# An attention and gating layer on eight cores: both heads of a pair in one unit, cast copies in DRAM, cached K transposed by DMA

**Profile.** How to read it: one execution, slowest core, us unless ns; L and a number is a source line. 1 busy time by engine, 2 the same in 40 slices (tenths; PEclk the granted TensorE clock), 3 DMA queues, 4 the chain that set the end, 5 groups by cost and what they waited for, 6 DMA issues and landing times.

```text
span 1215.0 us, 20635 instructions; the slowest of 8 cores (1202.4 to 1215.0 us)
## 1 busy us (share of the span) xinstructions
PE 1021.3 (84%) x6807; PEld 592.2 (49%) x6872; DVE 559.8 (46%) x915; ACT 457.1 (38%) x791; POOL 291.5 (24%) x305
## 2 busy tenths in 40 slices
PE   0459998999999898789999268889897797889996
PEld 0125444555554343345644146667675575644442
DVE  1237322565665601684166325555655454314343
ACT  2225332445453233442122125645555455521211
POOL 1114111222345611231033402423423322100000
PEclk9879999999999999899999669989999999899998
DMA  9777223233352399009800787899988977223332
GB/s 221 138 141 146 76 75 106 77 132 129 124 171 91 67 214 165 3 1 151 137 1 1 90 105 111 135 138 141 141 123 121 144 131 124 61 105 139 139 143 74
DMA packets 134950, 137.63 MB, mean 113 GB/s; under 512 B 42928, under 2 KB 122032, under 8 KB 129424
## 3 DMA queue, kind: packets, MB, share of 16 engines
q0 software_dynamic: 74320, 55.50, 34.9%
q1 hardware_dynamic: 60528, 80.82, 21.8%
HBM read 165.18 MB, written 26.54 MB: 158 GB/s over the span
## 4 chain that ended last, share of the span: by engine, by line
PE 62%; DMA 17%; DVE 7%; issue 7%; ACT 5%; POOL 1%; DVEq 0%; ACTq 0%; SPq 0%; POOLq 0%
PE ps L607 30%; PE ps L741 10%; PE ps L680 5%; DMA arena<-w_in 4%; PE ps L605 4%; PE ps L653 4%; DMA arena<-vscr 3%; PE ps L669 3%; DMA arena<-cv 3%; DMA v_own<-arena 2%; PE ps L591 1%; ACT arena L839 1%; DMA arena<-ck 1%; PE ps L617 1%; DMA arena<-b_s 1%
## 5 line engine op out<-in xcount | busy, mean ns | idle before, releaser
L607 PE MATMUL ps<-arena 128*128 128x512 bf16 (+1 forms) x2122 | 489.9, 385 | 64.9 <-DVE arena L900 32.5
L607 PEld LDWEIGHTS ps<-arena 128*128 128x128 bf16 (+1 forms) x2176 | 210.0, 99 | 311.9 <-issue 82.2
L1120 POOL TENSOR_TENSOR arena<-arena 128x512 f32<-128x512 f32 (+1 forms) x68 | 100.8, 1483 | 324.5 <-ACT arena L783 324.5
L680 PE MATMUL ps<-arena 128*128 128x344 bf16 (+1 forms) x768 | 151.2, 327 | 21.4 <-DMA arena<-w_in 13.3
L839 ACT ACTIVATE arena<-ps 128x512 bf16<-128x512 f32 x160 | 94.5, 593 | 158.0 <-PE ps L653 157.6
L921 DVE TENSOR_TENSOR arena<-arena 128x256 f32<-128x256 f32 (+1 forms) x68 | 68.1, 1001 | 150.2 <-ACT arena L783 149.0
L741 PE MATMUL ps<-arena 128*128 128x512 bf16 (+1 forms) x565 | 125.1, 382 | 5.3 <-DVE arena L1062 4.8
L1017 DVE TENSOR_TENSOR arena<-arena 128x512 bf16<-128x512 bf16 x160 | 76.7, 481 | 106.2 <-ACT arena L839 105.5
L653 PE MATMUL ps<-arena 128*128 128x64 bf16 (+2 forms) x592 | 104.7, 307 | 4.2 <-DVE arena L993 3.4
L680 PEld LDWEIGHTS ps<-arena 128*128 128x128 bf16 x768 | 80.5, 106 | 51.8 <-issue 24.3
L669 PE MATMUL ps<-arena 128*128 128x128 bf16 (+2 forms) x736 | 86.3, 264 | 21.9 <-DMA arena<-vscr 12.4
(11 more groups left out here) (108 smaller groups left out, 984.7 us busy)
## 6 DMA issues: line engine op xcount, KB each, us to landing
arena<-w_in POOLq DMA_DIRECT2D x10, 2048.0 KB, 25.2
arena<-x_halo SPq DMA_DIRECT2D x16, 1024.0 KB, 7.8
arena<-x_own SPq DMA_DIRECT2D x16, 1024.0 KB, 5.4
vscr<-arena SPq DMA_DIRECT2D x48, 192.0 KB, 2.3
arena<-w_in POOLq DMA_DIRECT2D x8, 1024.0 KB, 17.8
arena<-ck POOLq DMA_DIRECT2D x32, 256.0 KB, 8.9
arena<-cv POOLq DMA_DIRECT2D x32, 256.0 KB, 10.9
y_own<-arena SPq DMA_DIRECT2D x8, 1024.0 KB, 4.3
```

What stands on the lines that cost most here:

```text
L607: ins = E.matmul(out=nbank(k)[0:nt, :], lhsT=xnT[:, j, t0:t0 + nt], rhs=W[:, j, :], start=(j == 0), stop=(j == 15))
L680: ins = E.matmul(out=gbank(g), lhsT=WG[w % 3][:, j, cs:cs + 128], rhs=xnT[:, j, t0:t0 + nt], start=(j == 0), stop=(j == 15))
L1120: E.tensor_tensor(out=rt_.rearrange("p (h f) -> p h f", h=8)[0:nt], in0=raw_.rearrange("p (h f) -> p h f", h=8)[0:nt], in1=C, op=ALU.mult) ...
```

**Timings so far.**

| what | value |
|---|---|
| time, median of 3 runs | 1213.01 us (1210.36 to 1220.5) |
| profiled execution, its own time | 1216.86 us |
| its span, slowest core | 1215.0 us (cores 1202.4 to 1215.0) |
| granted TensorE clock, by core | 0.945 to 0.950 |
| busy, share of the span | PE 84%, VectorE 46%, ScalarE 38%, GpSimd 24% |
| DMA | 137.63 MB, mean 113 GB/s |

**Computes.**

```python
z = _rms_norm(x, norm_g) @ w_in
q, k, v, ga, u, vc, gb = jnp.split(z, SPLITS, axis=-1)      # each 1024 columns
q = _rope(q, pos); k = _rope(k, pos)
u = gelu(u); vc = _layer_norm(gelu(vc), ln_g, ln_b)
...
DILATIONS = ((128, 1), (512, 4), (2048, 16))
for window, d in DILATIONS:                                 # keys at distances 0, d, .., window
    s = q @ k.T * HEAD_DIM ** -0.5                          # in the sample also against the cache
    p, lse = _softmax_lse(s, band_mask)
    outs.append(p @ v); lses.append(lse)
oa = _combine(outs, lses)
...
oc = u * (tril(w_s) @ vc + b_s)                             # in chunks of 128 positions
...
a = oa * silu(ga); c = oc * silu(gb)
y = _rms_norm(x + concat([a, c]) @ w_out, final_g)
```

**Change tried.** Attention units take both heads of a pair: twenty units for a pair, with the two heads side by side in one matmul's moving columns, and two accumulators (four banks of PSUM). The gate product keeps one bank; VectorE copies it to SBUF, and the gate's function reads the copy. Of the two accumulators ScalarE copies one and VectorE the other. During the projections the used rows of the cache and all of w_out are cast to bf16 into scratch in DRAM, where they are loaded from later; cached K is loaded transposed by DMA on SyncE's queue, without TensorE's transposes and VectorE's copy of them. Gate and first cache loads are issued at places within the projections. The first eight blocks go through one piece of weights after the other, and later pieces and blocks are asked for at other points; six table buffers become eight, three V store buffers two. Sample steps lie in every second unit.

```diff
-    out = [nat(n, 0) for n in range(4)] + [nat(n, 1) for n in range(4)]
-    out += [nat(n, p) for n in (4, 5) for p in (0, 1)]
-    out += [nat(n, 2) for n in range(6)]
-    out += [nat(n, p) for n in (6, 7) for p in (0, 1, 2)]
-    out += [nat(n, 3) for n in range(8)]
+    out = [nat(n, p) for p in range(4) for n in range(8)]
...
-        if k == 1:
+        if k == 6:
             ev.append(('W', 2))
-        if k == 5:
+        if k == 14:
             ev.append(('W', 3))
...
+        if FIRST_MID <= k < FIRST_MID + 48 and (k - FIRST_MID) % 5 == 0 and (k - FIRST_MID) // 5 < 8:
+            ev.append(('PC', (k - FIRST_MID) // 5))
+        if k == LAST_OF_P[7] + 4:
+            ev.append(('PG', 0))
+        if k == LAST_OF_P[8] + 1:
+            ev.append(('PG', 1))
+        if k == NT - 1:
+            ev.append(('PG', 2))
...
-        ss += [(it, 1), (it, 2), (it, 3)]
+        ss += [(it, 3), (it, 4)]
...
-    ev, pos, gpos, late = [], 2, 0, []
+    ev, pos, gpos, late, made = [], 2, 0, [], 0
     for u in range(160):
-        h, i = u // 10, u % 10
+        h, i = u // 20, u % 20
+        if h >= 1 and i == 0:
+            ev.append(('QZ', h))
         ev.append(('QK', u))
+        if made < len(late) and late[made][0] <= u:
+            ev.append(('GY', late[made][1]))
+            made += 1
...
-        if u % 6 != 5 and pos < len(ss):
+        if u >= 1 and u % 2 == 1 and pos < len(ss):
...
+    kscr = nc.dram_tensor("kscr", [4, 1024, 1024], BF16, kind="Internal").ap()
+    cvscr = nc.dram_tensor("cvscr", [4, 1024, 1024], BF16, kind="Internal").ap()
+    woscr = nc.dram_tensor("woscr", [D, D], BF16, kind="Internal").ap()
     vscr = nc.dram_tensor("vscr", [3072, 8 * 192], BF16, kind="Internal").ap()
 
     w_in_v = w_in.rearrange("(j p) c -> p j c", p=128)
-    w_out_v = w_out.rearrange("(j p) c -> p j c", p=128)
+    w_out_v = woscr.rearrange("(j p) c -> p j c", p=128)
...
-        XY = ps[:, 0:1024]
-        pkt = psb[:, 6 * 1024:7 * 1024].rearrange("p (m c) -> p m c", m=8)
...
+        XY = ps[:, 0:2048].rearrange("p (e t) -> p e t", e=2)
...
-            return ps[:, (2 + u % 2) * 512:(3 + u % 2) * 512]
+            return ps[:, (4 + u % 2) * 512:(5 + u % 2) * 512]
 
         def gbank(g):
-            return ps[:, (4 + g % 2) * 512:(4 + g % 2) * 512 + GTILES[g][3]]
+            return ps[:, 6 * 512:6 * 512 + GTILES[g][3]]
...
+            if i < 4:
+                return [(sl(4 * i + s, 128, 16), sl(4 * i + s, 64, 16), 128 * s, 64) for s in range(4)]
+            if i == 4:
+                return [(slice(1920, 2048), slice(0, 128), 0, 128), (slice(2944, 3072), slice(896, 1024), 256, 128)]
+            if i < 12:
+                m = i - 5
+                return [(slice(2048 + 128 * m, 2176 + 128 * m), slice(128 * m, 128 * m + 256), 0, 256)]
+            r = i % 4
+            if i < 16:
+                return [(sl(2048 + r, 128, 4), sl(r, 256, 4), 0, 256)]
+            return [(sl(2560 + r, 128, 4), sl(512 + r, 128, 4), 0, 128), (sl(1536 + r, 128, 4), sl(r, 128, 4), 256, 128)]
...
-                        ins = E.matmul(out=ps_unit(u)[:, c:c + nq], lhsT=KT[:, hp, kt], rhs=QZ[:, e, qs], start=True, stop=True)
+                        ins = E.matmul(out=ps_unit(u)[:, c:c + 2 * nq].rearrange("p (e q) -> p e q", e=2), lhsT=KT[:, hp, kt], rhs=QZ[:, :, qs], start=True, stop=True)
...
-                    for n, (vt, pc, oc) in enumerate(unit_values(u)):
-                        ins = E.matmul(out=XY[:, oc], lhsT=Vt[:, vt, 64 * e:64 * e + 128], rhs=PTf[u % 3][:, pc], start=(u % 10 == 0 and n < 2), stop=False, skip_group_check=True)
+                    for e in range(2):
+                        for n, (vt, pc, oc) in enumerate(unit_values(u, e)):
+                            ins = E.matmul(out=XY[:, e, oc], lhsT=Vt[:, vt, 64 * e:64 * e + 128], rhs=PTf[u % 3][:, pc], start=(u % 20 == 0 and n < 2), stop=False, skip_group_check=True)
...
-                        if g >= 2:
-                            E.wait_ge(s_gf, g - 1)
+                        if g >= 1:
+                            E.wait_ge(s_gx, g)
...
-                elif ev[0] == 'SS' and ev[2] == 1:
-                    it = ev[1]
-                    qi, sub = it // 2, it % 2
-                    E.wait_ge(s_kc[qi % 2], 32 * (qi // 2 + 1))
-                    if it >= 1:
-                        E.wait_ge(s_ktc, it)
-                    for m in range(8):
-                        ins = E.transpose(out=pkt[:, m, :], in_=Kc[qi % 2][:, m, 128 * sub:128 * sub + 128], identity=ident)
-                    ins.then_inc(s_strs, 1)
-                elif ev[0] == 'SS' and ev[2] == 2:
+                elif ev[0] == 'SS' and ev[2] == 3:
                     it = ev[1]
                     b, hp = it // 2 % 4, it // 8 * 2 + it % 2
                     s = it % 2
-                    E.wait_ge(s_ktc, it + 1)
-                    E.wait_ge(s_qs, 10)
-                    if it >= 2:
-                        E.wait_ge(s_sexp, it - 1)
+                    E.wait_ge(s_kc[it // 2 % 2], 16 * (it // 4 + 1))
+                    E.wait_ge(s_qs, 11)
+                    if it >= 1:
+                        E.wait_ge(s_sos, it)
                     for m in range(8):
-                        E.matmul(out=pSs[s][:, m, :], lhsT=KTc[s][:, m, :], rhs=QsBD[:, b, hp, :], start=True, stop=True)
+                        E.matmul(out=pSs[s][:, m, :], lhsT=Kc[it // 2 % 2][:, it % 2, 128 * m:128 * m + 128], rhs=QsBD[:, b, hp, :], start=True, stop=True)
...
+                elif ev[0] == 'XC':
+                    hp = ev[1]
+                    E.wait_ge(s_pv, 20 * (hp + 1))
+                    if hp >= 1:
+                        E.wait_ge(s_fm, 4 * hp)
+                    E.activation(out=XYc[0], in_=XY[:, 0, :], func=AF.Copy).then_inc(s_xc, 1)
...
+                elif ev[0] == 'GE':
+                    g = ev[1]
+                    nt = GTILES[g][3]
+                    E.wait_ge(s_g, g + 1)
+                    if g >= 1:
+                        E.wait_ge(s_gf, g)
+                    E.tensor_copy(out=gc[:, 0:nt], in_=gbank(g)).then_inc(s_gx, 1)
...
+                elif ev[0] == 'GY':
+                    g = ev[1]
+                    nt = GTILES[g][3]
+                    E.wait_ge(s_gex, 3 * g + 3)
+                    if g >= 3:
+                        E.wait_ge(s_gm, g - 2)
+                    E.tensor_tensor(out=gy[g % 3][:, 0:nt], in0=gc[:, 0:nt], in1=gx[:, 0:nt], op=ALU.mult).then_inc(s_gf, 1)
...
+        def load_cache_v(E, qi):
+            cs = slice(256 * (qi // 4), 256 * (qi // 4) + 256)
+            E.dma_start(out=Vc[qi % 2], in_=cvscr[qi % 4, :, cs].rearrange("(r i) c -> i r c", r=8)).then_inc(s_vc[qi % 2], 16)
+
+        def load_cache_kt(E, qi):
+            cs = slice(256 * (qi // 4), 256 * (qi // 4) + 256)
+            E.dma_start_transpose(out=Kc[qi % 2], in_=kscr[qi % 4, :, cs]).then_inc(s_kc[qi % 2], 16)
+
+        def cast_cache(E, src, dst, b, sg):
+            E.dma_start(out=dst[b, 0:512, :].rearrange("(r i) c -> r i c", r=4), in_=src[b, 1536:2048, :].rearrange("(i r) c -> r i c", r=4)).then_inc(sg, 16)
+            E.dma_start(out=dst[b, 512:1024, :].rearrange("(r i) c -> r i c", r=4), in_=src[b].rearrange("(i r) c -> r i c", r=16)[0:4]).then_inc(sg, 16)
...
+                elif ev[0] == 'PC':
+                    i = ev[1]
+                    if i < 4:
+                        cast_cache(E, ck, kscr, i, s_pck)
+                        cast_cache(E, cv, cvscr, i, s_pcv)
+                    else:
+                        rs = slice(512 * (i - 4), 512 * (i - 3))
+                        E.dma_start(out=woscr[rs, :], in_=w_out[rs, :]).then_inc(s_pcw, 16)
+                elif ev[0] == 'PG':
+                    if ev[1] == 0:
+                        E.wait_ge(s_mixd, 9)
+                        E.wait_ge(s_tm, len(MULS))
+                        E.dma_start(out=mtab.rearrange("p m f -> p (m f)"), in_=mtab_d).then_inc(s_mtin, 16)
+                        E.dma_start(out=masks.rearrange("p b m q -> p (b m q)"), in_=masks_d).then_inc(s_mkin, 16)
+                        E.wait_ge(s_nat, LAST_OF_P[7] + 1)
+                        for w in range(2):
+                            load_gate(E, w)
+                    elif ev[1] == 1:
+                        E.wait_ge(s_nat, LAST_OF_P[8] + 1)
+                        E.wait_ge(s_pcv, 128)
+                        load_cache_v(E, 0)
+                        load_gate(E, 2)
+                    else:
+                        E.wait_ge(s_nat, NT)
+                        load_cache_v(E, 1)
...
+        def load_v(E, hp, part):
+            cs = slice(hp * 192, hp * 192 + 192)
+            if part == 0:
+                E.dma_start(out=Vt[:, 0:16, :], in_=vscr[0:2048, cs].rearrange("(k r) c -> k r c", r=16)).then_inc(s_vin[0], 16)
+            elif part == 1:
+                E.dma_start(out=Vt[:, 16:25, :], in_=vscr[1920:3072, cs].rearrange("(m p) c -> p m c", p=128)).then_inc(s_vin[1], 16)
```

(91 more changed lines are left out.)

193 lines of the change are left out of this document (74 added, 119 removed).

**Effect.** Slower: a run takes 17.0% more time than it did.

The changed kernel takes 1417.91 us (median of 4, 1416.5 to 1432.84) against 1213.78 us of the kernel before: a ratio of 1.170, 95% interval 1.161 to 1.180. The profiled execution spans 1415.0 us. The forecast was 1150 us.

What follows compares the result with a forecast made beforehand. TensorE was taken to set the pace behind the projections, busy 80 to 86%. Terms 25 + 10 + 22 + 30 + 10 - 25 - 10 = 62 us off 1213 gave about 1150 us, 8 times in 10 between 1095 and 1200.

Steps and rivals of the forecast that it cites:

- The casts: Projections: casts reading 50 MB in DRAM delay block loads and the next weights somewhat, adding 10 us.
- way to a slower kernel: Projections: 50 MB need over 300 us, channel weights held up 60 us or more; about 1240 us; slower by over 1%: 0.10.
- the first waits: Attention: waits of 13.3 us for gate weights and 13.6 us for K go by earlier loads, some 25 us.
- The start: First eight blocks: TensorE works on the first weight piece while the second lands, saving some 10 us, an estimate.
- the 256 transposes: Attention: transposes of cached K leave TensorE, saving 22 us.
- the sample masks: Attention: sample value products waited 11.7 us for their mask; two units between the steps save some 10 us.
- The score matmuls: Attention: both heads in one matmul turn 14.8 us into about 11.1, saving 30 us over eight pairs, an estimate.
- the fit: Score matmul cost from 146 ns at 64 columns and 284 ns at 256: 0.72 ns a column more.
- the single bank of PSUM for the gate product: Attention: with one bank, most of 48 tiles start behind a VectorE copy queued behind a mask, adding 25 us.

**Why the prediction was wrong.**

The prediction named a gain of 62 us and gave 1150 us; the kernel takes 1418, 17% more than before. It failed in the direction, and mainly at one step.

**The casts were priced at 10 us and cost 164.** During the projections the changed kernel copies 50 MB of the cache and of w_out to bf16 in DRAM. The prediction said that these casts would delay block loads and the next weights somewhat. With the casts cut to 3 of 50 MB and all else of the change kept, the time fell from 1418 to 1254 us, and the stretch of the projections that holds them from 352 to 195 us. That is the main cause of the outcome. Three things lie on the path; how the 164 us divide among them was not measured. First, work against room: the casts keep the 16 DMA engines for 216 us (0.613 of 352 us), and the same stretch of before, 189 us, left 119 us free. The numbers for this comparison stood in the profile: the prediction itself put 50 MB at 160 GB/s, over 300 us. It told this only as the way to a slower kernel, at 1240 us, and then wrote 10 us into the sum. Second, GpSimd: it is the engine that hands in the casts, and it also does a multiplication for every tile of K. It stood for 61.85 and 55.09 us while handing in a cast that otherwise takes 1.1 us, each time until an earlier cast had landed, and VectorE and TensorE waited behind it. The Trainium skill, "DMA: Bandwidth & Descriptors", section "SWDGE vs HWDGE vs iDMA", says that a cast in a DMA is issued from GpSimd only; in this trace every cast does stand on GpSimd's queue. Third, the loads beside them: a block of x landed in 18.9 us and not 5.7, and the chain waited 36, 40 and 21 us for blocks and V stores.

The prediction's way to a slower kernel had the casts hold up the weights of the channel branch. They did not: the stage behind the stretch took 294 us against 292. With the same casts spread over a hundred tiles the kernel took 1328 us, and there they did, with 54 us of waits for weights in that stage. So 90 of the 164 us went with the spreading and 74 stayed: it is not only that the casts were handed in too fast.

**The loads were moved to a place where they cost more.** Of the DMA work in the attention stage the prediction counted the first waits, 13.3 us for gate weights and 13.6 for K, and these did go. In all TensorE waited 42 us for DMA in that stage before, and not at all in the changed kernel, where the DMA engines are busy for 0.50 of the stage and not 0.82. How much of this came of the casts and how much of the earlier issue of the first loads was not tried. The stage is no shorter: 412 us against 407.

**The start was forecast 10 us shorter and became 29 us longer.** That TensorE could work on the first weight piece while the second lands was half of the matter. With the first eight tiles on eight new blocks, each tile needs the next norm, 16 transposes and their copies, on engines that take them up only after the bank of the last tile is emptied; the loop takes 14 us a turn, with TensorE at 0.73 to 0.83 of its clock. With the old order of these tiles and of their loads put back alone, the first eight blocks ended 27.6 us earlier and the kernel took 1394 us.

**The attention stage was to lose 62 us and gained 5.** What was to go did go: the 256 transposes, 22 us, and the waits for the first K, for the gate's weights and for the sample masks. Two terms were mis-sized.

The score matmuls were to save 30 us by joining two heads, and saved one: 104.7 us became 103.5. Of the gain of 30, 14 us were never there: by form the matmuls of before are busy for 50.0, 37.5 and 31.4 us, 119 in all, which the fit meets with 8 times 14.8, but forms overlap in time, and together they took 104.7. The rest is the price of the joined ones, which the fit put at 8 times 11.1, or 89 us. It read a fixed price and 0.72 ns a column out of two forms, though the 64-column form reads Q at a stride of 16, and the 256-column form side by side in seven of eleven cases and at a stride of 4 in the others. The 128 columns at a stride of 16 cost 285 ns each where it says 192, 12 us more over 128 of them. At that stride the price doubles with the columns, 146 ns for 64 and 285 ns for 128; when the kernel read 128 neighbouring columns in their place, each took 118 ns and the attention stage 391 us. The Trainium skill, "SBUF — State Buffer", section "Door 1: The DMA port swizzle", says that SBUF has lines of 16 bytes, that an access that crosses to a new line pays, and that 8 bf16 can be strided over for free; of TensorE's columns it does not speak. At a stride of 16 the run agrees in kind. At a stride of 4 it does not: in the changed kernel 256 columns start a median of 210 ns apart, and 108 side by side. K is read at a stride of 4 there too, but a stride of K did not set the price at 16.

The other term is the single bank of PSUM for the gate product: 25 us more were named, and TensorE's wait for it rose from 8.1 to 70.6 us, 62 more. With VectorE's copy of the bank and the gate's multiplication put ahead of the mask alone, the wait fell to 45.3 us and the stage to 377 us; that the rest belongs to having one bank is likely and was not tested. The gate products themselves also took longer, 166.9 us busy against 151.2. Their median is 310 ns in both kernels, but about a fifth of them, and not a tenth, start some 287 ns behind the last and not 145, twice the distance, as at the lower of the two clocks (1.2 and 2.4 GHz); the granted clock of the stage was 0.88 and not 0.90.

With casts cut, the old start and the early copy together the kernel took 1193 us, 0.977 of before (0.971 to 0.983). These three account for the loss. What the rest of the change is worth, with casts that cost nothing and the early copy that it did not have, is some 20 to 30 us, not 62.

**What to carry to other kernels.**

Before work is moved into a stage "with room", multiply out both sides for that stage: engine time that the work takes against engine time that is free, and compare with its length. Then look at what shares its queue and what else the issuing engine does, in order, for the critical chain; here loads that TensorE had waited 42 us for were moved to a place where they cost 164. A cost per column holds only within one access pattern: fit it on forms with the same stride, or not at all.

**What the runs showed of the hardware.**

A DMA from DRAM to DRAM that casts was dear: 25 MB written took 216 us of all 16 engines, where 22.6 MB of block loads and stores took 76 (0.215 of 352 us) in the same stretch. A load of K that transposes, 512 KB, landed in a median of 6.5 us beside 5.2 us for a plain load of V of the same size, so the transposition itself was no burden here. And GpSimd's handing in of a cast, 1.1 us otherwise, stood for 62, 55 and, with the casts spread, 14 us, each time until 0.4 us after an earlier cast had landed. TensorE's matmul pays for the stride of its moving columns: 128 of them at a stride of 16 bf16 cost 285 ns busy, and side by side 118, with K at the same stride.
